# Paged keys transposed in 32x32 squares on VectorE from a quadrant layout, with decode scores on two row halves, in a two-layer hybrid decoder step

### What is the reference?

```python
kmean = jnp.mean(kb.astype(jnp.float32), axis=3)                 # MoBA: mean key of each 256-key block
gate = jnp.einsum('bhqd,bhnd->bhqn', qc.astype(jnp.float32), kmean)
...
_, sel = lax.top_k(gate, topk)                                   # 3 of 4 past blocks, and the own one
...
s = jnp.einsum('bhqd,bhqnkd->bhqnk', qc, ks).astype(jnp.float32) * scale
p = jax.nn.softmax(s.reshape(B, H, qb, -1), axis=-1).reshape(s.shape)
...
# FoX
s = jnp.einsum('bhqd,bhkd->bhqk', qc, kh).astype(jnp.float32) * scale + ct[..., None] - c[:, :, None, :]
p = jax.nn.softmax(s, axis=-1)
return jnp.einsum('bhqk,bhkd->bhqd', p.astype(vh.dtype), vh)
```

### Which lines change?

Each page is loaded by four DMAs instead of two, 32 partitions each, so that a partition holds four tokens (one in each block of 32 tokens) with half of the heads, each 32-wide half of a head's features beside the others in the free dimension. One VectorE transpose per block, of 128 x 1536 in squares of 32x32, puts features on partitions: pages 0 and 1 of a block lie on partitions 0 to 63 and 64 to 127, 32 of the features of a head on each quadrant. TensorE's 12 transposes and the three PSUM copies of keys are gone. The scores of a block become 15 matmuls on each half of the rows (64 rows, 128 keys), in two PSUM banks. Queries are laid out to fit, half of the copies by VectorE and half by ScalarE. ScalarE copies a block's scores to SBUF with their row sums; VectorE then takes only the maximum, from SBUF. Heads get other rows, which changes how value products and outputs are paired.

```diff
+ROW_OF = (0, 32, 16, 8, 40, 48, 64, 96, 80, 72, 104)
+PAIR_AT, SINGLE_AT = (0, 96, 192, 288), (48, 144, 240, 320)
+SCORE_CALLS = tuple((g, (24 if g < 3 else 16) * c + PAIR_AT[g], j + c) for c in range(2) for g, j in enumerate((0, 2, 6, 8))) + \
+    ((0, SINGLE_AT[0], 4), (1, SINGLE_AT[1], 4), (2, SINGLE_AT[2], 10), (3, SINGLE_AT[3], 10)) + \
+    ((0, SINGLE_AT[0] + 24, 5), (1, SINGLE_AT[1] + 24, 5), (2, SINGLE_AT[2] + 24, 11))
...
-                        block, a_ = divmod(Q * NPG + pg - 4, 2)
-                        sp.wait_ge(keys_turned, 3 * block + 2 + a_)
+                        sp.wait_ge(keys_turned, block - 1)
                     page = sp.value_load(pages[0:1, q * NPG + pg:q * NPG + pg + 1], min_val=0, max_val=NPOOL - 1)
-                    sp.dma_start(key_pages[:, s, 0:AW], kmv[:, ds(page + L * NPOOL, 1), :].rearrange("p a c -> p (a c)")).then_inc(k_in[s], 16)
-                    sp.dma_start(key_pages[:, s, AW:AW + BW], kfv[:, ds(page + L * NPOOL, 1), :].rearrange("p a c -> p (a c)")).then_inc(k_in[s], 16)
+                    for v in range(2):
+                        r, w = slice(64 * u + 32 * v, 64 * u + 32 * v + 32), 192 - 64 * v
+                        sp.dma_start(key_pages[r, s, :, 0:192],
+                                     kmv[:, ds(page + L * NPOOL, 1), :, 192 * v:192 * v + 192].rearrange("c a t f -> c (a t) f")).then_inc(k_in[s], 16)
+                        sp.dma_start(key_pages[r, s, :, 192:192 + w],
+                                     kfv[:, ds(page + L * NPOOL, 1), :, 192 * v:192 * v + w].rearrange("c a t f -> c (a t) f")).then_inc(k_in[s], 16)
...
+                def copy_scores(i):
...
+                    act.wait_ge(block_scores_done, L * BLOCKS + i + 1)
...
+                    act.activation(weight_rows[:, 256 * n:256 * n + 256].rearrange("p (u c) -> p u c", u=2), PS[0:ROWS, 3:5, 128 * n:128 * n + 128], ACT.Copy,
+                                   accum_out=block_sums[:, q, n:n + 1]).then_inc(scores_copied, 1)
...
+                def turn_keys(i):
+
+                    block = L * BLOCKS + i
+                    dve.wait_ge(k_in[i % 2], 128 * (block // 2 + 1))
+                    dve.wait_ge(past_in, 2 * block + 2)
+                    if block >= 2:
+                        dve.wait_ge(block_scores_done, block - 1)
+                    settle(dve)
+                    dve.transpose(keys_t[i % 2][:, :, :].rearrange("p t f -> p (t f)"), key_pages[:, i % 2, :, :].rearrange("p t f -> p (t f)")).then_inc(keys_turned, 1)
...
-                    ch.mark(dve.tensor_reduce(gate_sums[:, 0, n:n + 1], c[0:64], AX.X, ALU.add))
-                    dve.tensor_reduce(minus_max[:, q, n:n + 1], c, AX.X, ALU.max, negate=True).then_inc(block_max_ready, 1)
+                    dve.wait_ge(scores_copied, L * BLOCKS + i + 1)
+                    dve.tensor_reduce(minus_max[:, q, n:n + 1], weight_rows[:, 256 * n:256 * n + 256], AX.X, ALU.max, negate=True).then_inc(block_max_ready, 1)
...
-                        last = te.transpose(PS[:, bank, 128 * j:128 * j + 128], key_pages[:, pg % 4, 128 * pr:128 * pr + 128], ident)
-                    last.then_inc(keys_turned, 1)
...
-                    for m in range(2):
-                        for g, w in enumerate(GROUP_ROWS):
-                            last = te.matmul(o[g], qz[:, q, 2 * g + m, 0:w], k[:, GROUP_TILES[g][m], :, :], start=m == 0, stop=m == 1)
+                    te.wait_ge(keys_turned, L * BLOCKS + i + 1)
+                    if L * BLOCKS + i:
+                        te.wait_ge(scores_copied, L * BLOCKS + i)
+                    settle(te)
+                    k = keys_t[i % 2][:, :, :].rearrange("p t (j c) -> p j t c", c=32)
+                    for x, (g, at, j) in enumerate(SCORE_CALLS):
+                        w = GROUP_ROWS[g]
+                        for u in range(2):
+                            r = slice(64 * u, 64 * u + 64)
+                            last = te.matmul(PS[32 * g:32 * g + w, 3 + u, 128 * n:128 * n + 128], qz[r, q, at:at + w], k[r, j],
+                                             start=x < 4, stop=x >= len(SCORE_CALLS) - 4)
```

More of the change, by code:

```diff
@@ L104 @@
 C, _w0 = {}, 0
-for _n, _w in (("ident", 128), ("ones", 128), ("blk", 128), ("perm", 128), ("cos", NT), ("sin", NT),
-               ("causal", 384), ("lmask", (LEVELS + 1) * 128), ("reset", NT), ("newmask", DB * DS),
+for _n, _w in (("ident", 128), ("ones", 1), ("blk", 128), ("perm", 128), ("cos", NT), ("sin", NT),
+               ("causal", 384), ("lmask", LEVELS * 64), ("diagonal", 128), ("reset", NT), ("newmask", DB * DS),
                ("later", 128), ("seqof", DB), ("place", NBLK),
-               ("bsel", 64), ("eps", 1)):
+               ("bsel", 40), ("eps", 1)):
     C[_n] = (_w0, _w)
@@ L122, in constants @@
     put("ident", np.eye(128))
-    put("ones", np.ones((128, 128)))
+    put("ones", np.ones((128, 1)))
     put("blk", (i[:, None] // 64 == i[None, :] // 64).astype(np.float32))
@@ L139, in constants @@
     put("causal", np.concatenate([tri, np.zeros((128, 128)), tri], 1))
-    lm = np.zeros((128, LEVELS + 1, 128))
+    lm = np.zeros((128, LEVELS, 64))
     for l in range(LEVELS):
         h = 1 << l
-        s, t = i[:, None], i[None, :]
-        lm[:, l] = (s // (2 * h) == t // (2 * h)) & (s % (2 * h) < h) & (t % (2 * h) >= h)
-    lm[:, LEVELS] = np.eye(128)
+        s, t = i[:, None], i[i % (2 * h) >= h][None, :]
+        lm[:, l] = (s // (2 * h) == t // (2 * h)) & (s % (2 * h) < h)
     put("lmask", lm)
+    put("diagonal", np.eye(128))
     reset = np.ones((128, NT))
@@ L158, in constants @@
     put("seqof", (k[:, None] // DS == np.arange(DB)[None, :]).astype(np.float32))
-    bsel = np.zeros((128, 2, 32))
-    for e, (g, at) in enumerate(((0, 0), (0, 8), (1, 0), (1, 8), (0, 16))):
-        bsel[64 + e, g, at:at + DS] = 1.0
+    bsel = np.zeros((128, 40))
+    for e, at in ((0, 0), (3, 8), (2, 16), (1, 24), (4, 32)):
+        for half in range(2):
+            bsel[64 * half + 32 + e, at:at + DS] = 1.0
     put("bsel", bsel)
@@ L210, in read_by_act @@
 def read_by_act(name):
-    return name[1] == "squares" or name[1] == "keys" and name[3] != 1 or name[1] == "weights" and name[3] == 0
+    return name[1] == "squares" or name[1] == "weights" and name[3] == 0
 def ring_reads():
@@ L272, in trunk @@
         pages = sb("pages", [1, DB * NPG], I32)
[L274 to L275 removed]
+        past = sb("past", [128, 2 * BH * DB * NPG])
+        qz = sb("qz", [128, DB, QUERY_COLS])
         ncn = sb("ncn", [BH, NT + 64])
@@ L286, in trunk @@
         with ExitStack() as r9:
-            keys_t = [sb(f"keys_t{n}", [128, 12, 128], F32, r9) for n in range(2)]
+            keys_t = [sb(f"keys_t{n}", [128, 4, 384], F32, r9) for n in range(2)]
             weight_cols = sb("weight_cols", [128, 9, ROWS], F32, r9)
@@ L396, in trunk @@
         prompt_state_ready, prompt_state_copied, state_products_ready = (sem(n) for n in ("prompt_state_ready", "prompt_state_copied", "state_products_ready"))
-        k_in = [sem(f"k_in{j}") for j in range(4)]
+        k_in = [sem(f"k_in{j}") for j in range(2)]
         v_in = [sem(f"v_in{j}") for j in range(NPG)]
@@ L443, in decay_views, with query_copies @@
             return h, view(3 if l % 2 == 0 else 1), view(2)
+        def query_copies(u):
+            queries = P[:, 0:6 * NT].rearrange("p (j t) -> p j t", j=6)[:, :, SEQ:NT].rearrange("p j (b t) -> p j b t", t=DS)
+            to = qz[:, :, :].rearrange("p b (o t) -> p o b t", t=DS)
+            for h, h2 in QUERY_PAIRS:
+                v = 1 if h in (3, 4, 9) else 0
+                for c in range(2):
+                    o, o2 = query_at(h, c) // DS, query_at(h2, c) // DS
+                    r = slice(64 * (h % 2) + 32 * c, 64 * (h % 2) + 32 * c + 32)
+                    yield (to[64 * u + 32 * v:64 * u + 32 * v + 32, o:o2 + 1:max(o2 - o, 1)],
+                           queries[r, h // 2:h2 // 2 + 1:max(h2 // 2 - h // 2, 1)])
         def settle(eng):
@@ L510, in _ @@
                         sp.dma_start(*second).then_inc(second_half_in[s], 16)
-                kmv = a["cache_moba_k"].rearrange("l n p h d -> p (l n) (h d)")
-                kfv = a["cache_fox_k"].rearrange("l n p h d -> p (l n) (h d)")
+                kmv = a["cache_moba_k"].rearrange("l n (t c) h d -> c (l n) t (h d)", c=32)
+                kfv = a["cache_fox_k"].rearrange("l n (t c) h d -> c (l n) t (h d)", c=32)
                 def key_page(q, pg):
-                    Q, s = L * DB + q, pg % 4
+                    block, u = divmod((L * DB + q) * NPG + pg, 2)
+                    s = block % 2
                     if q == 0 and pg < 4:
@@ L617, in add_past @@
                     q, n = divmod(i, NBLK)
+                    level = i - LEVEL0 - 1
+                    if 0 <= level <= LEVELS:
+                        pool.wait_ge(decay_logs_ready, L * 8 + level + 1)
+                    if i == 6:
+                        pool.wait_ge(products_cleared, L + 1)
+                    if i == 0 and L:
```

(99 more changed lines are left out.)

109 lines of the change are left out of this document (49 added, 60 removed).

### Where does the old version spend its time?

The page is one execution under the profiler, slowest core; times in us unless marked ns, Lnnn a source line. Parts: engine busy times, 40 slices in busy tenths (PEclk is TensorE's granted clock), DMA queues, the critical chain, the costliest instruction groups (busy, mean ns, idle before and its releaser), DMA issues. The chain is left out here.

```text
span 1707.6 us, 35370 instructions
## 1 busy us (share of the span) xinstructions
PE 1613.0 (94%) x13333; PEld 1498.8 (88%) x13333; DVE 1042.5 (61%) x1768; ACT 674.3 (39%) x987; POOL 181.4 (11%) x345
## 2 busy tenths in 40 slices
PE   6999999999898699999999999999898878999998
PEld 6999999976676599999999999999566657999997
DVE  6666557766485566665566665566656735666654
ACT  4333333445453553333343333425555444433322
POOL 0000000022454100000000000000235520000000
PEclk9999999999898899999999999999899988999999
DMA  6444446556677444444444444654677863544444
GB/s 200 149 150 152 152 137 146 127 179 221 208 240 235 146 149 150 150 155 138 148 156 151 153 142 141 161 136 125 214 221 228 257 202 94 180 147 147 141 146 138
DMA packets 282235, 282.34 MB, mean 165 GB/s; under 512 B 43022, under 2 KB 271046, under 8 KB 281990
## 3 DMA queue, kind: packets, MB, share of 16 engines
q1 hardware_dynamic: 266338, 234.28, 44.9%
q0 software_dynamic: 14464, 46.48, 8.5%
q10 hardware_dynamic: 1316, 0.03, 0.1%
HBM read 274.34 MB, written 6.40 MB: 164 GB/s over the span
## 5 line engine op out<-in xcount | busy, mean ns | idle before, releaser
L1707 PE MATMUL PS<-xh,whi 128*128 128x320 f32 x1840 | 576.1, 313 | 13.5 <-DVE xl L1021 7.3
L1707 PE MATMUL PS<-xl,whi 128*128 128x320 f32 x1840 | 569.4, 309 | 0.0
L1707 PE MATMUL PS<-xh,wlo 128*128 128x320 f32 x1840 | 569.3, 309 | 0.0
L687 ACT ACTIVATE whi<-raw 128x2048 fp32r<-128x2048 f32 (+1 forms) x181 | 330.9, 1829 | 565.1 <-PE PS L1707 560.2
L1012 DVE TENSOR_TENSOR wlo<-raw,whi 128x2048 fp32r<-128x2048 f32 (+1 forms) x181 | 395.2, 2185 | 237.2 <-ACT whi L687 235.5
L1707 PEld LDWEIGHTS PS<-xh,whi 128*128 128x128 f32 x1840 | 346.3, 188 | 16.7 <-DVE wlo L1012 10.7
L1707 PEld LDWEIGHTS PS<-xh,wlo 128*128 128x128 f32 x1840 | 346.2, 188 | 1.5
L1707 PEld LDWEIGHTS PS<-xl,whi 128*128 128x128 f32 x1840 | 346.1, 188 | 0.0
L1707 PE MATMUL PS<-hh,whi 128*128 128x320 f32 x704 | 217.7, 309 | 0.0
L1707 PE MATMUL PS<-hl,whi 128*128 128x320 f32 x704 | 217.5, 309 | 0.0
L1707 PE MATMUL PS<-hh,wlo 128*128 128x320 f32 x704 | 217.5, 309 | 0.0
(11 more groups left out here) (271 smaller groups left out, 1842.0 us busy)
## 6 DMA issues: line engine op xcount, KB each, us to landing
raw<-in_ffn_w_gate SPq DMA_DIRECT2D x45, 1024.0 KB
raw<-in_ffn_w_up SPq DMA_DIRECT2D x45, 1024.0 KB
raw<-in_ffn_w_down SPq DMA_DIRECT2D x32, 1024.0 KB
key_pages<-in_cache_moba_k SPq DMA_DIRECT2D x128, 192.0 KB, 3.2
raw<-in_w_in SPq DMA_DIRECT2D x46, 512.0 KB
value_pages<-in_cache_moba_v POOLq DMA_DIRECT2D x118, 192.0 KB, 3.6
key_pages<-in_cache_fox_k SPq DMA_DIRECT2D x128, 160.0 KB, 4.1
value_pages<-in_cache_fox_v POOLq DMA_DIRECT2D x118, 160.0 KB, 4.3
```

The lines of the kernel that those rows point to most:

```text
L687: act.activation(whi[s][:, 0:nk, 0:w], raw[s][:, 0:nk, 0:w], ACT.Copy).then_inc(hi_done[s], 1)
L1707: last = te.matmul(out, w[wslot][r, kt, cols], x[r, at, :], start=start and n == 0 and m == 0, stop=stop and n == len(ktiles) - 1 and m == 2)
```

### How long did it take before?

| what | value |
|---|---|
| time, median of 3 runs | 1700.94 us (1697.45 to 1704.56) |
| span of the profiled execution | 1707.6 us |
| TensorE matmul busy | 1613.0 us, 94% |
| VectorE busy | 1042.5 us, 61% |
| ScalarE busy | 674.3 us, 39% |
| GpSimd busy | 181.4 us, 11% |
| decode stage of layer 0, 433 to 593 us: PE, DVE, ACT busy | 133.68, 93.68, 73.85 of 160 us |
| the same stretch: granted clock, DMA share | 0.89, 0.69 |
| 500 to 540 us: DMA share | 0.88 |
| starts of the scores of blocks 1 to 3 of layer 0 | 375.52, 379.86, 383.52 us |
| the same of the last two blocks of layer 0 | 563.59, 567.50 us |
| one sum over 64 x 256 scores on VectorE (L1385) | 0.41 us |

### Faster or slower?

Change in run time: +2.5%.

The changed kernel takes 1743.7 us (median of 4 runs, 1737.09 to 1744.63) against 1702.75 us of the kernel before: a ratio of 1.025, with a 95% interval of 1.020 to 1.030. It is slower by about 41 us.

What follows compares the result with a forecast made beforehand. In the decode stages TensorE is busiest, but SyncE's eight key loads a block were to bound light blocks: -32 us from TensorE and +45 from loads, with some overlap, about +9 us, giving 1710 us, range 1668 to 1742.

Steps and rivals of the forecast that it cites:

- 32 us won by TensorE: Decode stages: 12 transposes a block go, scores become 60 smaller matmuls; some 0.5 us a block, 32 us over 64 blocks.
- 45 us lost to eight key loads a block instead of four: Decode stages: SyncE issues 5.3 us a block instead of 3.2; 15 light blocks a layer grow by 1.5 us, +45 us.
- The two terms of the sum: Decode stages: -32 us from TensorE's saved work and +45 us from key loads, with some overlap, about +9 us.
- the credit to TensorE: Decode stages: TensorE wins 0.2 to 1.0 us a block, some 0.5, or 32 us over 64 blocks.
- the price of the loads: Decode stages: eight key loads a block slow light blocks, +45 us; heavy blocks hide them.
- what SyncE has to issue: SyncE's key loads in decode blocks: 2 x (1.10 + 3 x 0.51) = 5.3 us a block instead of 3.2.
- 15 light blocks a layer: Decode blocks now about 4 us, too short to hide 5.3 us of load issue; each grows by 1.5 us.
- if nothing else bound: Condition on TensorE's gain of 32 us over 64 decode blocks: no other engine or load sets the pace.
- The matmuls with 64 rows that the forecast counted by: Scores of the kernel before: 14 records with 64 rows, 0.53 us or 38 ns each, so 60 take up to 2.3 us.
- mostly hides: VectorE in decode blocks: transpose less a removed copy and sum adds 0.5 us a block, queued before TensorE's inputs, but mostly hidden.
- VectorE's transpose: Decode blocks: turning 1,536 columns, judged by the 2,048 column row, takes about 1.6 us.
- The way to the other side: Decode stages: row halves fully side by side, two-block prefetch gives slack, TensorE keeps 1 us a block: 1660 us; faster 0.33.

Runs made afterwards that it cites:

- no reloads: Keys loaded for each layer's first two blocks only, other blocks reusing them: changed kernel 1666.23 us (0.978), kernel before with the same cut 1668.4 us (0.981).

### Why the time came out above the forecast

**What was forecast.** Slower by about 9 us, at 1710 us, with 1668 to 1742 as the range: 32 us won by TensorE, which loses its 12 transposes a block, and 45 us lost to eight key loads a block instead of four, with some overlap. Measured was 1743.7: slower, as said, by some 41 us, and just outside the range.

**The main cause is the way the keys are loaded.** Eight loads a block instead of four, in packets of 768 and 512 bytes, 32 partitions each. With everything else of the change kept and each page loaded by two loads over 128 partitions (9% fewer bytes), the kernel took 1683 us, 60 below the changed kernel and 14 below the kernel before. VectorE's wait for key loads ahead of its transposes went from 93 to 28 us. Against the kernel before as timed beside each, the 60 are 55. The fewer bytes were not tried alone; at the price of the packets below, 33 us for three quarters of them, they would be worth some 4 us, an estimate. The loads have two parts: four more loads a block with smaller packets cost 37 us (1683 to 1721), the layout by quadrant with the remaining bytes 18 to 23 (1721 to 1744).

**The two terms of the sum.** Both failed, in the same direction. With whole loads as the point between, the change without its loads gained 14 us for the 32 forecast, and the loads cost 60 for 45. With the point between at no reloads, the change gained 2 us (1668 to 1666), and its loads cost 77 us where the kernel before pays 32: 45 more, the forecast's number, from another mechanism than the forecast's. So the credit to TensorE fell short by 18 to 30 us and the price of the loads by 0 to 15.

**What was right: what SyncE has to issue.** The forecast counted 5.3 us of issue a block instead of 3.2. The trace shows loads 0.50 us apart in a page and 1.08 between pages, 5.2 us. The Trainium skill, DMA: Bandwidth & Descriptors, in its rules for kernel authors, advises one transfer over 128 partitions rather than two over halves; the runs agree: the kernel before with each load cut into two halves of the rows took 1763 us instead of 1701, with 0.47 us for an issue and 7.1 us of issuing a block.

**The step that failed on the side of the loads: issue time as the whole price.** The forecast charged 1.5 us to each of 15 light blocks a layer, a block of 4 us growing to the 5.3 us of issue. It said that a buffer can be refilled only after its transpose, and named packets, but gave neither a price. In the trace the round of a buffer is longer than its issue: turned at 502.28 us, first refill issued at 506.50, last issue over at 510.89, next transpose at 516.19, which is 13.9 us for two blocks or 7.0 a block. From the end of the last issue to the landing it is 5.3 of them. The first four intervals from scores to scores of layer 0 are light blocks, 3.3 to 4.3 us each without reloads; together they took 24.0 us in the changed kernel and 14.6 without reloads, 20.6 and 13.5 in the kernel before. Loads of a quarter of the size still cost: the changed kernel with them took 1710 us, 44 above the same kernel without reloads, and the remaining packets made up 33 more. By the queue's share of the stage of layer 0, a packet kept a DMA engine busy for 38 ns in the changed kernel (0.436 x 16 x 222 us over 40,528 packets), 51 ns before (0.39 x 16 x 207 us over 25,184), so three quarters of the time for 60% of the bytes; with eight loads over 128 partitions it was 32 ns (0.371 x 16 x 210 us over 38,556). The median from issue to landing was 3.8 us in the quadrant layout and 2.8 over 128 partitions. Why pieces for 32 partitions land later was not tried apart from their 10% more bytes.

**The same loads cost more in this kernel than in the other.** Cutting the loads by columns cost the kernel before 14 us, and the changed kernel 37. Both have buffers for two blocks. In the kernel before TensorE waits for one page at a time, turns the two of a block in 1.45 us and frees the first after two thirds of that; in the changed one VectorE waits for the whole block, and its buffer is free only after 1.78 us of VectorE's time. Both differ at once, and no run parted them: that the wait holds up whatever else stands in VectorE's queue is seen in the trace, but its share is argued, not shown.

**The step that failed on the side of the gain: TensorE's 32 us, "if nothing else bound".** The forecast expected about 0.5 us a block. The scores themselves were better: the 60 smaller matmuls take 1.12 us at the full clock, in place of 2.5 for transposes and scores, so 1.4 us a block are saved, 89 over 64 blocks. The matmuls with 64 rows that the forecast counted by, 38 ns each, did not show two row halves side by side; here it is 19 ns. Yet hardly any of it arrived: 2 us without reloads, 14 with whole loads and their fewer bytes. Without reloads the profiled stages, from first scores to last, were 10 us shorter than those of the kernel before without reloads, and 8 of these were lost outside the stages, where the forecast looked for no change. Two things stand against the gain inside the stages, and the runs do not part them. One is the granted clock, below. The other is VectorE: from 380 to 400 us without reloads it was busy 19.3 of 20 us, and shortening its transposes to a quarter gave another 13 us, in runs that spread over 17. But TensorE was busy all 20 of those 20 us too, at a granted clock of 0.62 where the kernel before had 1.00. The forecast gave VectorE's added 0.5 us a block no price, since it "mostly hides".

**What the forecast left out: the clock.** TensorE's granted clock in the stages fell from 0.92 to 0.70, and the scores went from 1.12 to 1.95 us where the granted clock was 0.50, the lower of its two levels (1.2 of 2.4 GHz). One such place comes right after a wait:

```profile
394.33 1.95 PE L1988 MATMUL PS<-keys_t,qz 64*32 64x128 f32 x60 [4.49 <-DVE keys_t L1428]
```

Without reloads TensorE was busy for 162 us of layer 0's stage at 0.76, in the kernel before without reloads for 174 at 0.95. Busy time multiplied by clock, a rough estimate, fell by 43 us, which is what the smaller scores should save there (32 x 1.4 us); the busy time fell by 13 only. So the clock takes back a good part of what was saved. By itself it does not make the kernel slower than before: with whole loads the clock was still 0.79 and 0.80, and the kernel was faster.

**VectorE's transpose** was put at 1.6 us and took 1.78. The forecast scaled a row whose mean, 2,185 ns, mixes two shapes; the shape of 2,048 columns alone takes 2,291 ns:

```profile
L1012 DVE TENSOR_TENSOR wlo<-raw,whi 128x2048 fp32r<-128x2048 f32 x163 | 373.4, 2291 | 217.1 <-ACT whi L687 215.7 <-DVE tokp L1156 0.2 <-DVE past L1163 0.2
```

The Trainium skill, Vector Engine (DVE) Microarchitecture Reference, section 3.8, has the transpose keep one element a cycle in each lane; 1,536 columns in 1,776 ns are 1.16 ns a column, beside 1.12 of the elementwise row, and the trace agrees that squares of 32x32 cost little beyond a pass over the data.

**A row misread.** The table of the kernel before calls the scores at 563.59 and 567.50 us those of the last two blocks of layer 0. They are the 30th and the 31st; the last began at 576.03, so a block took 6.5 us on average and not 6.2. Of the 31 intervals between scores in each layer 8 are under 4.5 us, where the forecast counted on 15 light blocks.

**The way to the other side**, 1660 us with the row halves fully side by side, had its first half right (19 ns a matmul) and its second wrong: the prefetch of two blocks had no slack for a round of 13.9 us.

### What carries over to other kernels?

A layout that spares TensorE its transposes has to be paid for by the loads: count loads per block on the issuing queue, time each from issue to landing, and compare the round of a buffer (use, wait, issue, landing), divided by the number of buffers, with the time of a block before counting what the engines save. Where a wait for a load moves from one in-order engine to another, look at what stands behind it in the new queue. And before crediting TensorE with work removed, ask which engine sets the pace without it and whether its clock stays up.

### What did the runs show of the hardware?

- Small matmuls on both row halves and four column groups went through at 19 ns each: 60 with 64 rows and 128 columns in 1.12 us at the full clock, 1.95 us at the lower one.
- The issue of a load on SyncE's queue took 0.32 to 0.33 us, but 0.47 when it covered partitions 0 to 63 or 64 to 127 of a page in two loads; in one place of the changed kernel an issue took 1.71 us.
- Loads for 32 partitions in four pieces each landed in 3.8 us, loads of like size over 128 partitions in 2.8 (medians of layer 0's stage; the first bring 10% more bytes in all).
- One VectorE instruction turned 128x1536 fp32 from SBUF to SBUF in squares of 32x32 in 1.78 us, 1.16 ns a column.
- A stage can run faster at a lower granted clock: 190 us at 0.79 with whole loads, 207 us at 0.92 before.
